# A two-layer MoE kernel: layer 0 orders its experts by count, gives 24 of 32 a 64-row form and runs their down product one expert behind

**Profile.** The page is one execution under the profiler, slowest core; times in us unless marked ns, Lnnn a source line. Parts: engine busy times, 40 slices in busy tenths (PEclk is TensorE's granted clock), DMA queues, the critical chain, the costliest instruction groups (busy, mean ns, idle before and its releaser), DMA issues.

```text
span 2573.6 us, 45838 instructions
## 1 busy us (share of the span) xinstructions
PE 2466.3 (96%) x19288; PEld 1445.9 (56%) x19289; DVE 1000.9 (39%) x2335; ACT 500.1 (19%) x999; POOL 198.8 (8%) x360
## 2 busy tenths in 40 slices
PE   6999999999998999999999989999999989999998
PEld 2445545454444467777667554567677455554553
DVE  2236546365575342222222251536458531111111
ACT  2022222222232011110111122223223111111111
POOL 3000001000000011111111100000000010000000
PEclk8999999999999999999999999999999989999999
DMA  9111116042434389999899952123466679999996
GB/s 313 66 66 66 50 65 242 21 142 96 123 103 141 121 301 400 415 406 388 346 383 401 347 163 98 66 82 111 151 181 204 224 303 411 415 421 417 419 418 274
DMA packets 134645, 602.30 MB, mean 234 GB/s; under 512 B 14145, under 2 KB 18913, under 8 KB 113857
## 3 DMA queue, kind: packets, MB, share of 16 engines
q1 hardware_dynamic: 115090, 558.14, 56.9%
q0 software_dynamic: 19440, 42.55, 5.4%
HBM read 594.18 MB, written 25.34 MB: 241 GB/s over the span
## 4 chain that ended last, share of the span: by engine, by line
PE 79%; DMA 11%; DVE 6%; issue 2%; ACT 1%; POOL 0%; SPq 0%; DVEq 0%; POOLq 0%; ACTq 0%
PE bank L1607 12%; PE bank L1461 11%; PE bank L1878 8%; PE bank L1870 7%; PE bank L1451 7%; DMA ring<-in_e_gate_dram 5%; PE bank L1620 5%; DMA ring<-in_e_down_dram 4%; PE score_banks L1895 4%; PE bank L1915 3%; PE bank L1778 2%; PE score_banks L1900 2%; PE score_banks L1656 2%; PE turned_banks L1666 2%; PE bank L1680 2%; PE bank L1860 2%
## 5 line engine op out<-in xcount | busy, mean ns | idle before, releaser
L1607 PE MATMUL bank<-HT,ring 128*128 128x512 f32 (+1 forms) x1024 | 342.3, 489 | 0.8 <-ACT scr L1133 0.4
L1461 PE MATMUL bank<-ring,HT 128*128 128x512 f32 (+1 forms) x800 | 297.1, 528 | 0.0
L1878 PE MATMUL bank<-scr,ring 128*64 128x80 f32 x7936 | 283.3, 233 | 4.9 <-issue 3.8
L1878 PEld LDWEIGHTS bank<-scr,ring 128*64 128x64 f32 x7936 | 277.2, 137 | 18.9 <-issue 18.7
L1607 PEld LDWEIGHTS bank<-HT,ring 128*128 128x128 f32 x1024 | 191.3, 191 | 124.8 <-issue 112.5
L1870 PE MATMUL bank<-ring,scr 128*64 128x256 f32 x1984 | 239.1, 392 | 9.0 <-DMA ring<-in_e_gate_dram 5.5
L1461 PEld LDWEIGHTS bank<-ring,HT 128*128 128x128 f32 x800 | 150.0, 191 | 133.5 <-issue 127.5
L1870 PEld LDWEIGHTS bank<-ring,scr 128*64 128x64 f32 x1984 | 137.0, 135 | 108.6 <-issue 16.5
L1451 PE MATMUL bank<-HT,ring 128*128 128x512 f32 (+1 forms) x512 | 195.1, 539 | 1.9 <-ACT HT L1133 1.9
L1404 ACT ACT_TABLE_LOAD x64 | 82.1, 1283 | 371.9 <-DVE scr L2745 191.5
L1451 PEld LDWEIGHTS bank<-HT,ring 128*128 128x128 f32 x512 | 96.2, 190 | 91.6 <-issue 88.4
(11 more groups left out here) (309 smaller groups left out, 2642.8 us busy)
## 6 DMA issues: line engine op xcount, KB each, us to landing
ring<-in_e_down_dram SPq DMA_DIRECT2D x64, 2048.0 KB, 20.2
ring<-in_e_up_dram SPq DMA_DIRECT2D x62, 2048.0 KB, 21.0
ring<-in_e_gate_dram SPq DMA_DIRECT2D x62, 2048.0 KB, 21.1
ring<-in_w_in_dram SPq DMA_DIRECT2D x34, 2048.0 KB, 7.9
ring<-in_w_mod_dram SPq DMA_DIRECT2D x32, 1024.0 KB, 5.3
ring<-in_w_mod_dram SPq DMA_DIRECT2D x8, 2048.0 KB, 21.7
ys<-consts POOLq DMA_DIRECT2D x1, 10240.0 KB, 35.8
ring<-in_w_branch_dram SPq DMA_DIRECT2D x4, 2048.0 KB, 8.0
```

What stands on the lines that cost most here:

```text
L1461: m = pe.matmul(bank[:, 0:width], HT[:, k, t * P:t * P + P], w[:, k, 0:width], start=k == 0, stop=k == KT_D - 1)
L1607: m = pe.matmul(bank[:, 0:NQ], w[:, k, (ft % 4) * P:(ft % 4) * P + P], HT[:, k, 0:NQ], start=k == 0, stop=k == KT_D - 1)
L1878: m = pe.matmul(ps[bank][rows_, f * cap:f * cap + cap], w[:, k, f * P + hf * HALF:f * P + hf * HALF + HALF], XTv[:, k, :], start=k == 0, s ...
```

**Old kernel.**

| what | before |
|---|---|
| time, median of 3 (lowest, highest) | 2572.48 us (2572.23, 2573.57) |
| span of the profiled execution | 2573.6 us (its own time 2573.57 us) |
| PE, DVE, ACT, POOL busy | 96%, 39%, 19%, 8% |
| layer 0, first gate product of the first expert | at 942.44 us |
| layer 0, last down product begins | at 1453.12 us |
| layer 1, first gate product | at 2091.35 us |
| layer 1, last gate or up matmul | at about 2551 us |
| share of 16 DMA engines, 1080 to 1120 / 1160 to 1200 / 1240 to 1280 / 1280 to 1320 us | 1.01 / 0.98 / 0.88 / 0.92 |
| share of 16 DMA engines, 2200 to 2300 us | 1.01 |
| granted TensorE clock, 1000 to 1160 / 1160 to 1240 us | 1.00 / 0.96 |

**Task.**

```python
def moe_ffn(t, w_router, router_bias, e_gate, e_up, e_down):
    scores = jax.nn.sigmoid((t @ w_router).astype(jnp.float32))
    sel = (scores + router_bias).reshape(T, N_GROUPS, EXPERTS_PER_GROUP)
    grp = jnp.argmax(lax.top_k(sel, TOP_K)[0].sum(axis=-1), axis=-1)
    ...                                  # the two best experts of that group, weights normalised
    def expert_block(args):
        xb, e = args
        hmid = jax.nn.silu(xb @ e_gate[e]) * (xb @ e_up[e])
        return hmid @ e_down[e]
    ...                                  # each token: weighted sum of its two experts' rows
```

**Modification.** VectorE makes a key of each expert's count, ranks the keys and, through two small matmuls on TensorE, an order list; experts 0 and 1 keep the first two places and expert 20 keeps place 20. SyncE and GpSimd read each turn's expert number from that list. The first eight turns are as before; the other 24 take layer 1's form of gate, up and down, with 64 slots, and their down weights are loaded in layer 1's layout (four whole rows to a partition instead of rows 128 apart). The counts and slot numbers of the 24 are lifted by 16, so that the second pass, which starts over 80, starts over 64 for them.

```diff
+WIDE = 8
+SORTED = (True, False)
+LIFT = CAP[0] - 64
...
# SyncE
+                def expert_at(e):
+
+                    if not SORTED[l] or (isinstance(e, int) and (e < 2 or e == APART)):
+                        return e
+                    return sp.value_load(order_i[0:1, e:e + 1] if isinstance(e, int) else order_i[0:1, bass.ds(e, 1)],
+                                         min_val=0, max_val=EXPERTS - 1)
...
-                    src = src.rearrange("a (p k) n -> p (a k) n" if c < 2 or TILED[l] else "a (k p) n -> p (a k) n", p=P)
+                    src = src.rearrange("a (p k) n -> p (a k) n" if c < 2 or tiled_ else "a (k p) n -> p (a k) n", p=P)
...
-                    with sp.Fori(1, APART // 2) as i:
+                    sp.wait_ge(order_ready, l + 1)
+                    with sp.Fori(1, WIDE // 2) as i:
                         for j in range(2):
                             load_hidden(2 * i + j - 2, 2 * i + j, j)
-                            load_down(2 * i + j - 2, 2 * i + j, j)
+                            load_down(2 * i + j - 2, 2 * i + j, j, False)
+                    for j in range(2):
+                        load_hidden(WIDE + j - 2, WIDE + j, j)
+                        load_down(WIDE + j - 2, WIDE + j, j, True)
+                    load_hidden(WIDE, WIDE + 2, 0)
+                    with sp.Fori(WIDE // 2 + 1, APART // 2 - 1) as i:
+                        for j in range(2):
+                            load_hidden(2 * i + j - 1, 2 * i + j + 1, 1 - j)
+                            load_down(2 * i + j - 2, 2 * i + j, j, True)
...
# GpSimd
+                def fetch_sorted(e, j, n_rows):
+
+                    which = expert_at(e)
+                    pool.wait_ge(xe_used, e + 1)
+                    pool.tensor_copy(idx[0:cap, j:j + 1], idx_all[0:cap, l, bass.ds(which, 1)]).then_inc(pool_step, 1)
+                    wait_alone(pool, (pool_step, base + e - 1))
+                    gather(idx[0:n_rows, j:j + 1], j, n_rows)
...
# TensorE
-                keep_clock(4)
-                evacuated(G[l, "rank", 2])
+                if SORTED[l]:
+                    pe.wait_ge(above_ready, l + 1)
+                    def places(bank):
+
+                        pe.matmul(bank[0:PN, 0:EXPERTS], ones[0:EXPERTS, 0:PN], RTR[0:EXPERTS, 1376:1376 + EXPERTS], start=True, stop=True)
+                        pe.wait_ge(place_ready, l + 1)
+                        return pe.matmul(bank[0:1, EXPERTS:2 * EXPERTS], LATE_C[0:EXPERTS, CAP[0]:CAP[0] + 1],
+                                         RTR[0:EXPERTS, 1408:1408 + EXPERTS], start=True, stop=True)
+                    dense(G[l, "rank", 3], places)
+                    evacuated(G[l, "rank", 3])
+                else:
+                    keep_clock(4)
+                    evacuated(G[l, "rank", 2])
...
-                    with pe.Fori(0, APART // 2) as i:
+                    with pe.Fori(0, WIDE // 2 - 1) as i:
                         for j in range(2):
-                            expert(i, j, True, False)
+                            expert(i, j, False)
                     for j in range(2):
-                        expert(APART // 2, j, True, True)
...
+                        expert(WIDE // 2 - 1, j, j == 1)
+                    tiled(WIDE // 2, 0, False, True, False, False)
+                    with pe.Fori(WIDE // 2, APART // 2 - 1) as i:
+                        tiled(i, 1, True, True, False, False)
+                        tiled(i + 1, 0, True, True, False, False)
...
# VectorE, before the first expert's rows are taken
+                    step(dve.scalar_tensor_tensor(out=KEYS, in0=CF[0:E, 0:32], scalar=float(E), in1=KEY_C, op0=ALU.mult, op1=ALU.add))
+                    step(dve.scalar_tensor_tensor(out=TRY, in0=KEYS, scalar=1.0, in1=ident[0:E, 0:E], op0=ALU.mult,
+                                                  op1=ALU.mult, accum_out=own))
+                    step(dve.scalar_tensor_tensor(out=ABOVE, in0=KEYS, scalar=own, in1=ones[0:E, 0:E], op0=ALU.is_gt,
+                                                  op1=ALU.mult, accum_out=rank_))
+                    dve.sem_inc(above_ready, 1)
+                    step(dve.tensor_scalar(jump, rank_, APART - 0.5, None, ALU.is_ge))
+                    step(dve.tensor_tensor(place, rank_, jump, ALU.add))
+                    dve.tensor_scalar(PLACE, const("expert")[0:E, :], place, None, ALU.is_equal).then_inc(place_ready, 1)
...
+                    step(dve.tensor_scalar(LIFTED, bank[0:PN, 0:32], float(E - 1 - WIDE) + 0.5, float(LIFT), ALU.is_le, ALU.mult))
+                    step(dve.tensor_tensor(CF[:, 0:32], CF[:, 0:32], LIFTED, ALU.add))
+                    step(dve.tensor_scalar(LIFTED, LIFTED, float(E), None, ALU.mult))
+                    free_step(g, dve.tensor_tensor(order_i[0:1, :], bank[0:1, 32:64], BACK_C, ALU.add))
+                    dve.sem_inc(order_ready, 1)
+                    step(dve.tensor_tensor(RK, RK, LIFTED.unsqueeze(1).to_broadcast([PN, 4, 32]), ALU.add))
...
+                def keep_rows(i, j, n):
+
+                    dve.wait_ge(y_full, 2 * n)
+                    dve.wait_ge(ys_stored[j], stored_before(l) + 16 * i)
+                    for hf in range(2):
+                        last = dve.tensor_copy(YS[0:HALF, j, hf * 512:hf * 512 + 512], ps[4][hf * HALF:hf * HALF + HALF, :])
+                    last.then_inc(y_done, 1)
```

More of the change, by code:

```diff
@@ L124, in shape_constants @@
     pick = np.where(m < HALF, q == 0, q == 16).astype(np.float32)
+    key = (EXPERTS - 1.0 - np.arange(EXPERTS)).astype(np.float32)
+    key[0], key[1], key[APART] = 2.0 ** 22, 2.0 ** 21, -2.0 ** 21
+    back = np.full(EXPERTS, -1.0, np.float32)
+    back[APART] = APART
     late = np.concatenate([np.broadcast_to(np.arange(CAP[0], dtype=np.float32), (P, CAP[0])),
-                           tok.reshape(P, L * 4).astype(np.float32) + 1.0], 1)
+                           tok.reshape(P, L * 4).astype(np.float32) + 1.0,
+                           np.broadcast_to(key, (P, EXPERTS)), np.broadcast_to(back, (P, EXPERTS))], 1)
     u, m2 = np.arange(2)[:, None], np.arange(P)[None, :]
@@ L271, in plan_dense @@
             order += [(l, name, count * t + i) for i in range(count)]
-        order += [(l, "rank", i) for i in range(3)]
+        order += [(l, "rank", i) for i in range(4 if SORTED[l] else 3)]
     return {key: g for g, key in enumerate(order)}
@@ L409, in hybrid_moe_kernel @@
         cnt_i = sb("cnt_i", [1, L, EXPERTS + 1], I32)
+        order_i = sb("order_i", [1, EXPERTS], I32)
         ss = small[:, 0:4]
@@ L802, in load_hidden, with load_down @@
                     load_expert(1, e, par)
-                def load_down(after, e, par):
+                def load_down(after, e, par, tiled_=TILED[l]):
+                    e = expert_at(e)
                     sp.wait_ge(y_full, 2 * (eb + after + 1))
-                    load_expert(2, e, par)
+                    load_expert(2, e, par, tiled_)
                 if TILED[l]:
@@ L999, in pick @@
                     pool.tensor_copy(scol[:, j, :].unsqueeze(2), col).then_inc(scol_ready, 1)
-                for e in range(3):
+                for e in range(2 if SORTED[l] else 3):
                     fetch(e, e % 2)
@@ L1013, in _ @@
                 else:
+                    pool.wait_ge(order_ready, l + 1)
+                    fetch_sorted(2, 0, CAP[0])
                     pool.wait_ge(rows_ready, l + 1)
                     pool.wait_ge(ys_cleared, 16 * (L - 1))
-                    with pool.Fori(0, EXPERTS // 2 - 2) as i:
+                    with pool.Fori(0, WIDE // 2) as i:
                         for j in range(2):
[L1018 to L1023, removed]
+                            fetch_sorted(2 * i + j + 3, 1 - j, CAP[0])
+                            put_sorted(2 * i + j, j, CAP[0])
+                    with pool.Fori(WIDE // 2, EXPERTS // 2 - 2) as i:
+                        for j in range(2):
+                            fetch_sorted(2 * i + j + 3, 1 - j, HALF)
+                            put_sorted(2 * i + j, j, HALF)
+                    put_sorted(EXPERTS - 4, 0, HALF)
+                    fetch_sorted(EXPERTS - 1, 1, HALF)
+                    for e in range(EXPERTS - 3, EXPERTS):
+                        put_sorted(e, e % 2, HALF)
+                step.n = base + (EXPERTS - 2 if SORTED[l] else EXPERTS - 4)
                 pool.wait_ge(cnt_ready, l + 1)
-                most = pool.value_load(cnt_i[0:1, l, EXPERTS:EXPERTS + 1], min_val=0, max_val=TOK)
+                most = pool.value_load(cnt_i[0:1, l, EXPERTS:EXPERTS + 1], min_val=0, max_val=TOK + LIFT)
                 if l < L - 1:
@@ L1398, in _, with gated @@
                 act.sem_inc(xe_used, 2)
-                def gated(n):
+                def gated(n, w):
                     act.wait_ge(g_full, n)
                     act.wait_ge(hid_ready, n)
-                    act.activation(SE[:, 0:hw], ps[2][:, 0:hw], ACT.Silu).then_inc(sg_ready, 1)
```

(74 more changed lines are left out.)

122 lines of the change are left out of this document (65 added, 57 removed).

**After the run.** New time over old: 0.9942, so faster.

The changed kernel takes 2557.26 us, the median of four runs (2556.62 to 2559.63), beside 2573.03 us for the kernel before (2572.23 to 2574.22). The ratio is 0.9942, with a 95% interval of 0.9931 to 0.9954: 15.8 us less, where 28 us were forecast.

The account below looks back on a forecast made before the run. TensorE (15.47 us per expert) and DMA nearly tied in layer 0; after the change the loads were to bound it. 2572.5 - 31 (loads) + 4 (start) gave about 2545 us, range 2530 to 2563 us.

Parts of the forecast that it names:

- The limits: Layer 0, per expert: TensorE falls from 15.47 to about 12.4 us, but loads hold the turn at about 15.7 us.
- The gap of the DMA engines around expert 20: Layer 0's DMA gap around expert 20 closes with layer 1's order of loads; no separate size given.
- The failed step: Layer 0 loads, 949 to 1453 us: at 414 GB/s, with gathers and scatters, 473 us instead of 504, 31 less.
- a quarter of the packets per MB: Layer 1's long down rows: 418 GB/s with a quarter of the packets per MB, against layer 0's 394 GB/s.
- The start: Ahead of the first expert: about a dozen VectorE steps and a cold start without clock-keeping matmuls add 3 to 4 us.
- The other side: One of the 24 exceeds 64 tokens, so the second pass runs: about 2610 us; slower by over 0.2% got 0.13.
- The milder miss: Layer 0 loads: packet size does not set the rate and only the gap closes, near 2566 us; no chance of its own.

**Why the prediction was right in its direction, and short in its sum.**

The forecast was 2545 us, about 28 us less than before; the median came to 2557.26 us, 15.8 us less. 2.9 us of the 15.6 us between the two traces lie ahead of the last router product, where nothing was changed: without this luck the change gained 12.7 us.

**The limits.** The forecast said that TensorE's turn would fall to about 12.4 us but that the loads would hold a narrow turn (64 slots, the new form) at about 15.7 us. Both came: 12.44 us where the loads were ahead, 15.6 us a turn from the twenty-fifth on. The gap of the DMA engines around expert 20, whose gate and up weights are loaded early, closed (share 0.90 before, 1.01 after, from 1240 to 1320 us).

**The failed step: the stream of loads, and nothing behind it.** The forecast took 31 us off for the loads, from the first reload to the last down product, which were to run at 414 GB/s of their time from one end to the other. This span went from 505.4 us to 483.8 us, 21.6 us less: the weights moved at 406 GB/s of their time. In the middle, from the third to the thirty-first turn, the kernel did take 423.1 us instead of 452.2 us, 29.1 us less, and that is where the measured gain comes from. But 1.0 us were lost ahead of the third turn, and 6.6 us between the thirty-first turn and the last down product (27.9 us instead of 21.3 us). There TensorE waited 3.9 us for the gather of the last expert, and the last down product came 9.6 us behind the last silu (ScalarE's activation on the gate product, by which the turns are timed) instead of 5.3 us, because down now runs one expert behind and two down products stand at the end.

**Behind the last down product.** The sum had nothing for it, and 2.8 us were lost there. The four modulation blocks of the next layer, 2 MB each, follow the expert weights through the same DMA engines. The first was issued 29.4 us ahead of the last scatter in the kernel before and 19.0 us ahead of it after. From the first gather of the outputs to layer 1's first large product it took 43.5 us instead of 38.9 us, because the last modulation product waited until 1458.09 us and held ScalarE and VectorE; a shorter way to the last scatter took 1.8 us off. With three quarters of these loads left out the 43.5 us were 38.9 us again, and the last scatter landed in 2.5 us instead of 6.8 us; the kernel ran at 0.9897 of before, with other values in layer 1. So in the changed kernel the loads hold this end: 85.5 us from the thirty-first turn to layer 1's first large product, 76.2 us with the loads cut. But the kernel before, with 76.1 us, had the same loads beside its last scatter (6.5 us), so its 76.1 us are no measure of what the loads cost.

Two other ways to regain that end fell. With the gather of the last expert issued earlier, the wait of 3.9 us vanished and the kernel stayed at 0.9946 of before, against 0.9942. With two modulation loads issued ahead of the last down weights, the wait moved to those and the kernel ran at 0.9971. Since the loads fill the DMA engines, an order of issue only chooses who waits.

**What the gain was put down to.** The forecast put the 31 us on the rate of the loads, raised by the long rows of down, and on the closed gap. The rows are the smaller part. With the changed kernel's down weights loaded in short rows again, the stretch from the third to the thirty-first turn took 430.0 us and the whole kernel ran at 0.9973 of before instead of 0.9942. So the long rows are worth 6.9 us of the 29.1 us (412 instead of 400 GB/s of the time that the weights had, from 1120 to 1400 us), and the rest of the change 22.2 us. The forecast had read a quarter of the packets per MB out of layer 1's rows; they show half (3423 for 49.87 MB against 3931 for 29.41 MB), as only down, a third of the weights, changes its rows.

The main cause of the gain is in the 22.2 us, and it has two parts of about the same size by the traces. One is the gap, as foreseen: in the kernel before the weights held 85.3% of the DMA engines' time between the twentieth and the twenty-fifth turn, and 96.3% with the change and short rows. Turns took up to 19.2 us there, while the two halves of expert 20, loaded ahead, lay ready; in the changed kernel the three shortest took 14.2, 12.45 and 12.45 us. The other part had no term in the forecast: the loads were ahead of TensorE, and the shorter turn used up that lead. Over the same turns 165.2 MB of weights were moved instead of 169.6 MB, two loads of 2 MB less, some 11.7 us at the 375 GB/s of the kernel before (an estimate). A lead can be used only once, and what was not yet loaded then follows at the end: the first modulation load was issued with the silu of the thirty-first turn before, and 15.2 us behind it after.

**The start.** The forecast allowed 3 to 4 us for the steps ahead of the first expert. From the last router product to the third turn it took 6.3 us more. The added VectorE steps moved the first gate product by 3.9 us. TensorE, without its clock-keeping matmuls, then ran its first products at half clock: the windows of the changed kernel read

```profile
938.00:940.00 2.00, 0.00 (x0) 0.00 (x0) 1.72 (x9) 0.00 (x0) 0.00 (x0) 0.50 0.00 0
...
944.00:946.00 2.00, 2.00 (x35) 2.00 (x34) 0.00 (x0) 0.00 (x0) 0.72 (x1) 0.50 1.07 375
```

with TensorE idle in the first and the granted clock (the third figure from the right) at 0.50 in both, the lower of its two levels, 1.2 GHz. In the kernel before, matmuls that only keep the clock filled 934.7 to 940.1 us, and the clock was back at 1.00 from 940 us. The first gate and up took 10.85 us instead of 9.85 us. From the third turn to the ninth, mostly the eight wide turns (80 slots, the old form), another 5.3 us were lost, inside the 29.1 us. These are now the experts with the most rows: from 960 to 1040 us the gathers and scatters moved 2.11 MB instead of 0.92 MB and had 8.1% instead of 3.6% of the DMA engines' time, and the weights 29.2 MB instead of 31.1 MB; TensorE then waited in the last two of these turns (17.4 and 18.9 us instead of 15.5 us).

**The other side.** The second pass over experts with more than 64 tokens did not run: the trace has no loads of it. The milder miss, that only the gap closes, was to give 2566 us. That is near what the change gave with short rows, 2565.78 us or 0.9973 of before; the long rows made the 0.9942 of it.

What stays open: how much of the 22.2 us is the form alone and how much the order by counts and the order of the loads, which came with it; what the long rows would give the old form, since taking the columns to match slowed TensorE itself (2757.95 us); and what the kernel before would gain with the modulation loads cut.

**What to carry to other kernels.**

Where two engines take nearly the same time per turn, making one of them faster can be worth more than the steady turn shows: here the steady turn did not move, but the slack closed a gap of the other engine and used up the lead of its loads. Count such a lead by its bytes, and count it once. Follow the stream that becomes the limit to its very end, past the loads that you are changing: the work of the last turns and whatever is queued behind them on the same engines now set the end. And when a wait is removed and nothing is gained, look at which load lands last before moving another one forward.

**What was not expected of the hardware.**

Reading every fourth float of the stationary side cost TensorE much: 217 ns for a weight load of 64 columns instead of 137 ns, and 283 ns instead of 233 ns for the matmul with 80 columns, which took the kernel from 2571.94 us to 2757.95 us. The Trainium skill's page SBUF — State Buffer, under "Door 1: The DMA port swizzle", says that consecutive accesses run at full rate while they stay within a line of 16 bytes and that each step to a new line pays; every fourth float is a new line, and this run agrees.

With all loads of 2 MB in rows of 16 KB the weights moved 3% faster than with one load in three in rows of 4 KB, 412 against 400 GB/s of the time that they had. The Trainium skill's page DMA: Bandwidth & Descriptors, under "Specifications", puts the least transfer for line rate at 512 bytes; here there was still a step from 4 KB to 16 KB, and the measurement decides.

A scatter of at most 64 rows took 2.5 us to land with most of the modulation loads left out, and 6.8 us beside them in the changed kernel. The Trainium skill's page DMA: Bandwidth & Descriptors, under "Issuing engines are not separate DMA queues", says that transfers of all issuing engines run interleaved on the same 16 DMA engines; the trace agrees.
